# Two of the four loads of every u tile issued by ScalarE instead of SyncE

**Trace summary.** The page is one execution under the profiler, slowest core; times in us unless marked ns, Lnnn a source line. Parts: engine busy times, 40 slices in busy tenths (PEclk is TensorE's granted clock), DMA queues, the critical chain, the costliest instruction groups (busy, mean ns, idle before and its releaser), DMA issues. The chain is left out here.

```text
span 2080.6 us, 32415 instructions
## 1 busy us (share of the span) xinstructions
PE 1917.9 (92%) x11569; PEld 1814.0 (87%) x11569; DVE 1352.3 (65%) x2580; ACT 890.6 (43%) x1936; POOL 871.6 (42%) x812
## 2 busy tenths in 40 slices
PE   7999989997878998988999999998799999999997
PEld 6978768886878997878899899998799999999996
DVE  2134623435422699999999966664377777777775
ACT  4031122334223332636878788885233333333333
POOL 4433313331303001635999998996022222222210
PEclk9999989998988999999999999998899999999999
DMA  7611162226234466998999899999599999999982
GB/s 170 123 52 51 48 166 83 77 69 226 72 63 90 106 192 191 256 251 232 261 255 288 243 283 286 281 280 273 189 312 350 332 349 339 341 348 332 354 303 83
DMA packets 312283, 447.32 MB, mean 215 GB/s; under 512 B 35996, under 2 KB 248476, under 8 KB 308796
## 3 DMA queue, kind: packets, MB, share of 16 engines
q1 hardware_dynamic: 275260, 311.02, 50.5%
q0 software_dynamic: 36864, 134.23, 20.4%
HBM read 375.79 MB, written 68.23 MB: 213 GB/s over the span
## 5 line engine op out<-in xcount | busy, mean ns | idle before, releaser
L1318 PE MATMUL ps<-x_high,uT_high 128*128 128x416 f32 x1024 | 374.7, 366 | 37.1 <-DVE uT_low L1310 36.9
L1915 PE MATMUL ps<-hid_high,v_high 128*128 128x416 f32 x1024 | 359.7, 351 | 12.5 <-DVE hid_low L1888 12.5
L1572 POOL TENSOR_SCALAR area<-iota_row,chosen 128x128 f32<-128x128 f32 x416 | 366.8, 894 | 2.9
L1318 PE MATMUL ps<-x_high,uT_low 128*128 128x416 f32 x1024 | 365.4, 357 | 0.0
L1318 PE MATMUL ps<-x_low,uT_high 128*128 128x416 f32 x1024 | 363.1, 355 | 0.0
L1915 PE MATMUL ps<-hid_low,v_high 128*128 128x416 f32 x1024 | 359.6, 351 | 0.0
L1915 PE MATMUL ps<-hid_high,v_low 128*128 128x416 f32 x1024 | 359.4, 351 | 0.0
L1231 POOL DMA_INDIRECT gathered_rows<-in_peer_v_dram,gathered_index x128 | 134.0, 1047 | 440.1 <-DVE gathered_acc L1268 350.7
L1859 ACT CAST v_high<-area 128x1024 fp32r<-128x1024 f32 x128 | 134.3, 1049 | 390.0 <-PE ps L1915 386.1
L1231 POOL DMA_INDIRECT gathered_rows<-in_peer_u_dram,gathered_index x128 | 154.5, 1207 | 233.0 <-DVE gathered_rows L1246 160.0
L1886 DVE TENSOR_TENSOR v_low<-area,v_high 128x1024 fp32r<-128x1024 f32 x128 | 156.8, 1225 | 137.6 <-ACT v_high L1859 137.6
(11 more groups left out here) (287 smaller groups left out, 3853.8 us busy)
## 6 DMA issues: line engine op xcount, KB each, us to landing
u_nat<-in_peer_u_dram SPq DMA_DIRECT2D x512, 128.0 KB, 5.4
area<-in_peer_v_dram SPq DMA_DIRECT2D x128, 512.0 KB, 5.5
hidden<-gelu_out SPq DMA_DIRECT2D x128, 208.0 KB, 4.0
routing<-dense SPq DMA_DIRECT2D x26, 1024.0 KB, 6.4
area<-hidden SPq DMA_DIRECT2D x120, 208.0 KB, 7.2
w_raw<-in_w_in_dram SPq DMA_DIRECT2D x44, 512.0 KB, 4.1
routing_in<-routing SPq DMA_DIRECT2D x16, 448.0 KB, 9.6
area<-routing SPq DMA_DIRECT2D x14, 448.0 KB, 9.7
```

What stands on the lines that cost most here:

```text
L1318: ins = self.nc.tensor.matmul(self.k.ps[:, b, 0:N], w[:, b, kk, :], x[:, kk, 0:N], start=(kk == 0 and p == 0), stop=(kk == KD - 1 and p == 2))
L1572: ins = nc.gpsimd.tensor_scalar(first[:, b % AREAS, f, :], iota[:, :], chosen[:, 0, c:c + 1], None, ALU.is_equal)
L1915: ins = nc.tensor.matmul(ps[:, kk, 0:N], v[:, b, kk * P:(kk + 1) * P], h[:, b, :], start=(n == 0 and p == 0), stop=(n == P - 1 and p == 2))
```

**Timings so far.**

| what | before |
|---|---|
| time, median of 3 (lowest, highest) | 2090.04 us (2077.48, 2090.3) |
| profiled execution: its own time | 2082.36 us |
| profiled execution: span of the trace | 2080.6 us |
| PE (TensorE matmul) busy | 1917.9 us, 92% |
| DVE (VectorE) busy | 1352.3 us, 65% |
| ACT (ScalarE) busy | 890.6 us, 43% |
| POOL (GpSimd) busy | 871.6 us, 42% |
| loads of u tiles | 512 issues of 128 KB, median 5.4 us to landing |

**Task.**

```python
def block(xb):
    q = (xb @ wq).reshape(nb, PEER_HEADS, 2, PEER_DKEY // 2)
    s = jnp.einsum('nhpd,hpkd->nhpk', q, sub_keys).astype(jnp.float32)
    sv, si = lax.top_k(s, PEER_TOPK)
    cand = (sv[:, :, 0, :, None] + sv[:, :, 1, None, :]).reshape(nb, PEER_HEADS, PEER_TOPK * PEER_TOPK)
    cidx = (si[:, :, 0, :, None] * PEER_NKEYS + si[:, :, 1, None, :]).reshape(nb, PEER_HEADS, PEER_TOPK * PEER_TOPK)
    fv, fi = lax.top_k(cand, PEER_TOPK)
    eidx = jnp.take_along_axis(cidx, fi, axis=-1)
    g = jax.nn.softmax(fv, axis=-1)
    u = expert_u[eidx]
    vv = expert_v[eidx]
    act = jax.nn.gelu(jnp.einsum('nhkd,nd->nhk', u, xb).astype(jnp.float32), approximate=False)
    return jnp.einsum('nhk,nhkd->nd', (g * act).astype(xb.dtype), vv)
```

**Modification.** Of the four loads of a u tile, each of which fills 32 partitions, the two for partitions 0 to 63 stay with SyncE, and the two for partitions 64 to 127 are issued by ScalarE, as the first thing of its step n, which comes behind the gelu of tile n - 1 and ahead of the split of tile n + 1. The first three tiles are still loaded by SyncE alone.

```diff
+UPPER, LOWER = (0, 1), (2, 3)
...
-    def load(self, sp, n):
+    def load(self, eng, n, parts=range(QUARTERS)):
+
         v = n % USLOTS
-        after(sp, self.turned, n - USLOTS + 1)
-        for a in range(QUARTERS):
-            sp.dma_start(self.u_nat[a * BLK:(a + 1) * BLK, v, :].rearrange("i (g d) -> i g d", g=P // BLK),
+        after(eng, self.turned, n - USLOTS + 1)
+        for a in parts:
+            eng.dma_start(self.u_nat[a * BLK:(a + 1) * BLK, v, :].rearrange("i (g d) -> i g d", g=P // BLK),
                          self.peer_u[0, n * P:(n + 1) * P, a * D // QUARTERS:(a + 1) * D // QUARTERS].rearrange("(g i) d -> i g d", i=BLK)
                          ).then_inc(self.u_loaded[v], 16)
...
         def _(sp):
             def step(n):
                 if n + USLOTS < P:
-                    hidden.load(sp, n + USLOTS)
+                    hidden.load(sp, n + USLOTS, UPPER)
...
             def step(n):
+                if n + USLOTS < P:
+                    hidden.load(act, n + USLOTS, LOWER)
                 if n + 1 < P:
                     hidden.split_high(act, n + 1)
```

**Predicted.** The prediction took VectorE as the limit at 740 to 840 us, and TensorE and GpSimd together from 1040 us. It summed 2090 + 8 (issues) + 2 (late lower half) = 2100 us, range 2078 to 2132.

**Outcome.** The kernel now needs 0.61% more time.

| what | before | after |
|---|---|---|
| time, median of 8 runs (lowest, highest) | 2085.33 us (2073.76, 2096.57) | 2098.57 us (2094.93, 2102.78) |
| ratio to before, 95% interval | | 1.0061 (1.0038 to 1.0085) |
| profiled execution: its own time, span | 2082.36 us, 2080.6 us | 2098.06 us, 2096.3 us |
| first gelu, last gelu of the loop | 697.8, 1466.0 us | 708.2, 1482.6 us |
| VectorE's wait for u tiles | 17.6 us, 10 times | 39.1 us, 21 times |

A forecast was written before the change was run, and what follows sets the result against it.

The forecast's parts named there:

- 8 us for the issues: Late search loop: two added ScalarE issues a step cost TensorE 0.1 us a step over the 80 or so late steps.
- 2 us for the late half: Search loop: a tile's lower half, issued about a step later, stalls only at times, 2 us in all.
- ScalarE's whole 1.0 us of spare time a step: From 1040 us: ScalarE's wait for the product ahead of gelu, 33.5 us over some 32 steps, all eaten by the issues.
- 5.4 us to landing against 9 us until the tile is turned: Lower half of a u tile: its landing time against the time until it is turned, so stalls come only at times.
- two queues would return little: u tile loads: faster issue returns few microseconds; strongest opposite case 2082 us, by removing late waits; faster by over 1% 0.06.

**Why the prediction was right in its time and wrong in the weights of its two costs.**

**The main cause.** The change slowed the kernel by 0.6% (2098.57 against 2085.33 us, ratio 1.0061, 1.0038 to 1.0085), in the main because the lower half of each u tile is issued later. SyncE issued the loads of tile n + 3 behind the store of tile n - 2; ScalarE issues its two behind the gelu of tile n - 1, about a step later. VectorE's wait for tiles rose from 17.6 to 39.1 us. With the two loads kept on ScalarE but a step earlier, the kernel took 1.0025 of before (0.9998 to 1.0053), with 12.6 us of waits: 2096.04 us against 2101.63 us for the changed kernel and 2090.89 us for the one before, all on the same chip, so the step of lateness is 5.6 of 10.7 us. With all loads on SyncE and the lower half late, the kernel took 1.0063 of before, with no issue on ScalarE at all; its tiles came later still (67.9 us of waits). Whether the other 5 us or so of the changed kernel are lateness, issues or scatter is open.

**The time.** 2100 us was forecast, in a range of 2078 to 2132, and within 1% as the likeliest: it came to 2098.57 us. The forecast ratio, 2100 over 2090, was 1.005. That agreement owes something to luck: of its two terms, 8 us for the issues and 2 us for the late half, the second measured 5.6 us and the first was not clear of noise.

**The step that failed: ScalarE's issues as the main cost.** The prediction had two issues of about 0.45 us each eat ScalarE's whole 1.0 us of spare time a step, bring it to 95% busy, and cost 8 us. The size of an issue was right (0.418 us, median). The rest was not. From 1000 to 1200 us ScalarE's wait for the product fell from 33.5 to between 16.0 and 23.0 us and did not vanish. An issue goes out while ScalarE's earlier work still runs, and hides, when ScalarE is behind; it delays the split by some 0.4 us when ScalarE was waiting, that is when there is time (90 times, 39.0 us in all). Twice the issues, all four loads on ScalarE a step earlier, held up the split by 139.6 us in all and took 1.0022 of before (0.9998 to 1.0046), no more than with two; at 8 us for two issues a step it would have been some 16 us, or 1.008. What the issues do cost is not settled: both kernels with early loads were 0.2% slower than before, and both intervals reach to just below 1.

**The step that was mis-sized: the late half.** The prediction named it, with 5.4 us to landing against 9 us until the tile is turned, and priced it at 2 us. It measured 5.6 us with two loads (the changed kernel against the one a step earlier) and, with the whole tile late by a step and all four loads on ScalarE, 0.9% of the time, some 18 us (1.0108 against 1.0022). The median landing leaves out the slow ones, which reach 17.8 us: one lower half, issued at 1357.3 us, let VectorE turn the tile only at 1367.0 us, 9.6 us later, after it had stood for 5.2 us. Moving the two issues a further part of a step back, off the way to the split, brought 119.3 us of waits and 1.0129. In the program VectorE turns a tile ahead of making the low part of the tile before, so behind a tile that has not come stands the low part that TensorE needs next: in that kernel VectorE stood 7.6 us, and TensorE then 3.6 us for the low part, and TensorE's waits for the low part came to 62.6 us. In the changed kernel itself this way is not seen in the profile: those waits were 39.3 us against 36.9 before, and behind the wait of 5.2 us TensorE did not stop. There the cost of lateness rests on the times of the runs. The Trainium skill, in DMA: Bandwidth & Descriptors, under the rules for kernel authors, says to issue a DMA early and wait on its semaphore late; the runs agree, a step earlier being worth 5.6 us here.

**The way to a faster kernel.** The prediction held that two queues would return little, since SyncE was not short of time, and gave faster by over 1% a chance of 0.06. That held: even with all loads early on ScalarE, and VectorE's wait for tiles down to 7.7 us, nothing was gained (1.0022). The Trainium skill, in DMA: Bandwidth & Descriptors, under issuing engines are not separate DMA queues, says that starting DMAs from several engines saves only the time of issuing; the runs agree, as the two kernels that spread or moved the early loads were at 1.0025 and 1.0022.

**The profiles of before and after side by side.** Their spans differ by 15.7 us, but 10.4 of them were there at the first gelu, before ScalarE issues its third load. With all four loads late on ScalarE the kernel came to its first gelu at 697.8 us, as the one before did, and the changed kernel, run again, at 711.9 us; so that part follows no order of the loads and is most likely chance. In the loop itself the changed kernel took 774.4 and 778.4 us in its two profiles against 768.2 us in the one profile of before, which is a single execution.

**What to carry to other kernels.**

When an issue is moved to another engine, ask first when it will now be issued: its place in the new engine's order cost 5.6 us here, and the issues themselves nothing that stood clear of noise. That an engine is not short of time does not make the place free. Compare the time left until the tile is used with the slow landings, not with the median. To hand a load to a busy engine, put it one step earlier, and where the instruction behind it waits for the same thing anyway. And a wait on an engine off the critical path is not yet a loss: look whether the engine behind it stopped.

**What was not expected of the hardware.**

ScalarE's issues overlapped with its own running work: at 1362.78 us a load went out while the activations of the routing ahead of the gelu were still running, and issues that held the split for 139.6 us in all left the time at 1.0022 of before. And the place of the first gelu, with the same instructions ahead of the loop, lay between 697.8 and 711.9 us in eight profiles. In the pair of before and after, the granted clock of TensorE differed in part of the stretch ahead; how much of the 10.4 us this makes is open:

```profile
200.00:300.00 100.00, 85.90 (x526) 70.32 (x526) 48.97 (x110) 16.29 (x42) 26.52 (x24) 0.91 0.41 109
```

```profile
200.00:300.00 100.00, 86.12 (x503) 68.53 (x502) 48.50 (x102) 14.21 (x37) 28.59 (x26) 0.88 0.39 104
```

In the same 100 us the clock was 0.91 of full speed before and 0.88 after, and TensorE got through 526 and 503 matmuls.
